# Attention scores of three token blocks gathered behind the value products, products of unequal width side by side

## The diff under test

For pairs n >= 1, parts 1 and 2 become one piece in the place of part 2, behind `attend`. It starts with head 0's block 1 and head 1's block 2, then block 0 of both, and then head 0's block 2 beside head 1's block 1. Part 1's old place and `other_half` stay for pair 0 alone. The piece waits for part 2's turn of `exp_done`, that is for all of the pair before; both signals of `scores_done` are given at its end. ACT's and DVE's streams are as they were.

```diff
@@ scores(n, part)
+                if part == 2 and n:
+                    product(pair, 0, 1)
+                    product(pair, 1, 2)
+                    additions(pair, 0, 1).then_inc(half_scored, 1)
+                    additions(pair, 1, 2)
+                    for x in range(2):
+                        product(pair, x, 0)
+                    for x in range(2):
+                        additions(pair, x, 0)
+                    pe.wait_ge(half_scored, g + 1)
+                    product(pair, 0, 2)
+                    product(pair, 1, 1)
+                    additions(pair, 0, 2).then_inc(scores_done, 1)
+                    additions(pair, 1, 1).then_inc(scores_done, 1)
+                    return
@@ other_half(n)
-                if 0 <= n < len(pairs):
+                if n == 0:
@@ the loop
                 turn(n - 1, 4)
-                scores(n + 1, 1)
                 if n == -1:
+                    scores(0, 1)
                     after_first()
                 attend(n - 1)
                 scores(n + 1, 2)
```

## The program it belongs to

```
for blk in range(s_ // Q_BLOCK):
    q0 = blk * Q_BLOCK
    q1 = q0 + Q_BLOCK
    logits = einsum('bhqd,bhkd->bhqk', q[:, :, q0:q1], k[:, :, :q1]) * scale
    logits = logits + bias                    # forgetting terms or a mask
    logits = where(kpos <= qpos, logits, NEG_INF)
    p = softmax(logits, axis=-1)
    outs.append(einsum('bhqk,bhkd->bhqd', p, v[:, :, :q1]))
```

## Where the time went without the edit

| what | value |
| --- | --- |
| median of 3 runs | 3532.62 us (3531.73 to 3533.25) |
| profiled execution, its own time | 3528.42 us |
| its span | 3526.8 us |
| PE busy | 3389.6 us, 96% of the span |
| DVE, ACT busy | 1836.6 us, 1156.8 us |

### Profiler output for the unedited kernel

One profiled execution on the slowest core, in us unless ns is written; L12 is line 12 of the kernel. 1 busy time (PEld: TensorE's weight loads), 2 busy tenths in 40 slices (PEclk: granted clock), 3 DMA queues, 4 the chain that ended last, 5 costly groups with the idle time before them and its releaser, 6 DMA issues.

```text
span 3526.8 us, 47543 instructions
## 1 busy us (share of the span) xinstructions
PE 3389.6 (96%) x19430; PEld 2754.6 (78%) x19436; DVE 1836.6 (52%) x2634; ACT 1156.8 (33%) x1744; POOL 160.0 (5%) x136
## 2 busy tenths in 40 slices
PE   9999999999999999998899999989999999999999
PEld 7887786788888888777588888756888886578887
DVE  6667546622353234888642236995323369853233
ACT  2222434522242223342342224245222333542222
POOL 0000000000000000000000002220000032100000
PEclk8999999999999999999999999999999999999999
DMA  6555221122222222210022222210222222112222
GB/s 260 182 185 203 85 109 37 67 101 95 96 102 88 101 98 96 93 61 4 22 99 95 96 96 96 72 60 37 88 100 99 101 91 72 37 54 96 95 96 83
DMA packets 47846, 330.29 MB, mean 94 GB/s; under 512 B 5312, under 2 KB 5568, under 8 KB 9280
## 3 DMA queue, kind: packets, MB, share of 16 engines
q1 hardware_dynamic: 41216, 290.09, 22.9%
q0 software_dynamic: 6464, 37.80, 2.9%
HBM read 325.77 MB, written 2.10 MB: 93 GB/s over the span
## 4 chain that ended last, share of the span: by engine, by line
PE 82%; DVE 13%; ACT 3%; issue 1%; DMA 0%; SPq 0%; DVEq 0%; ACTq 0%
PE PS L2156 25%; PE PS L2158 24%; PE PS L2157 24%; DVE WL L2664 2%; DVE A L1168 2%; PE PS L338 1%; DVE M L1167 1%; PE PS L2234 1%; PE PS L413 1%; PE PS L395 1%; ACT WH L2454 1%; PE PS L1513 1%; PE PS L343 1%; DVE A L1159 1%; DVE ATT L495 0%
## 5 line engine op out<-in xcount | busy, mean ns | idle before, releaser
L2664 DVE TENSOR_TENSOR WL<-RAW,WH 128x2048 fp32r<-128x2048 f32 x255 | 593.0, 2326 | 296.1 <-ACT WH L2454 295.5
L2454 ACT ACTIVATE WH<-RAW 128x2048 fp32r<-128x2048 f32 x255 | 486.6, 1908 | 174.8 <-PE PS L2158 161.5
L2156 PE MATMUL PS<-EH,WH 128*128 128x512 f32 (+1 forms) x1408 | 536.0, 381 | 5.2 <-DVE X L2787 3.1
L2158 PE MATMUL PS<-EH,WL 128*128 128x512 f32 (+1 forms) x1408 | 534.8, 380 | 0.0
L2157 PE MATMUL PS<-EL,WH 128*128 128x512 f32 (+1 forms) x1408 | 534.8, 380 | 0.0
L2156 PE MATMUL PS<-HH,WH 128*128 128x512 f32 (+1 forms) x1312 | 505.0, 385 | 22.8 <-issue 13.0
L2157 PE MATMUL PS<-HL,WH 128*128 128x512 f32 (+1 forms) x1312 | 497.7, 379 | 0.0
L2158 PE MATMUL PS<-HH,WL 128*128 128x512 f32 (+1 forms) x1312 | 497.1, 379 | 0.0
L2703 DVE TENSOR_TENSOR A<-SG,PS 128x512 f32 (+1 forms) x132 | 90.8, 688 | 761.5 <-ACT SG L2586 761.5
L2586 ACT ACTIVATE SG<-PS 128x512 f32<-128x512 f32 x132 | 79.1, 599 | 1062.0 <-PE PS L2158 1062.0
L2156 PE MATMUL PS<-WH,AH 128*128 128x512 f32 x1056 | 412.8, 391 | 0.3 <-DVE CV L2890 0.3
(11 more groups left out here) (436 smaller groups left out, 4208.1 us busy)
## 6 DMA issues: line engine op xcount, KB each, us to landing
RAW<-in_w SPq DMA_DIRECT2D x264, 1024.0 KB, 4.8
E<-in_ada POOLq DMA_DIRECT2D x28, 1024.0 KB, 5.0
E<-in_ada SPq DMA_DIRECT2D x4, 1024.0 KB, 11.5
G<-in_ada SPq DMA_DIRECT2D x4, 1024.0 KB, 19.9
X<-in_x SPq DMA_DIRECT2D x1, 2048.0 KB, 13.2
X<-in_xn POOLq DMA_DIRECT2D x1, 2048.0 KB, 11.8
out_x<-A SPq DMA_DIRECT2D x4, 512.0 KB, 2.8
R<-in_row_ffn_post POOLq DMA_DIRECT2D x4, 256.0 KB, 4.6
```

Source lines behind the costliest of these rows:

```text
L2156: nc.tensor.matmul(out, wh, xh, start=start, stop=False)
L2158: return nc.tensor.matmul(out, wl, xh, start=False, stop=stop)
L2454: nc.scalar.activation(PLACE[w][0], RAW[:, w % 2, :], ACT.Copy).then_inc(w_hi, 1)
L2664: nc.vector.tensor_tensor(PLACE[w][1], RAW[:, w % 2, :], PLACE[w][0].bitcast(F32), ALU.subtract).then_inc(w_lo, 1)
```

## Forecast, written ahead of the run

PE bounds fox from pair 1 on and the dsa pairs, DVE the diff pairs, DVE and ACT chains the ends. 0.7 us slower plus 1.6 for clock made 2.3: 3530.7 profiled, median 3534.9 us (+0.07%), range 3527 to 3544.

## Measured

Change in run time: +0.13%.

The changed kernel takes 3537.91 us (median of 20 runs, 3532.57 to 3540.96), the kernel before 3532.55 us in 20 runs on the same chips (3529.25 to 3538.3). The ratio is 1.0013, 95% interval 1.0007 to 1.0019, so 2.5 to 6.7 us slower, middle 4.6. That is inside the 0.2% (7.1 us) that the prediction takes as "the same", and a real loss all the same, since the interval leaves out 1.

A forecast was written before the change was run, and what follows sets the result against it.

The forecast's parts named there:

- Unequal couples: In the piece, a 256-column product beside a 384-column one lasts as long as a 384 couple, 0.85 us to the addition.
- Rival B: Unequal couples run in turn: each piece costs 1.26 us more, kernel +15 to +17 us, 3549 us; chance 0.11.
- The fox piece: Fox pairs: piece takes 4.15 us instead of 4.48, saving 0.33, as a PICK addition is held until the longer neighbour is done.
- (1) The ends: Last pair of each attention: block 1's head-1 half loses its free place in a wait, costing 0.84 us a layer, 0.91 in fox.
- (2) Fox pair 1: The piece waits for exps(0, 2): PE stands 1.9 us, pair 2's block 3 is 0.93 late, fox 1.2 us slower.
- (3) Squares: Dsa iterations with squares: ACT's copy comes late and attend waits, 0.75 us lost twice a layer, 1.5 in all.
- (4) The diff pairs: Attend waits for DVE's copies; layers enter the dsa pairs 0.8 to 0.9 us early in the first, 1.8 in the second.
- The layers' sums: Early entry, piece savings, ends and squares together: first layer 0.2 us slower, second 0.7 faster.
- (5) The clock: Half speed behind fox's new pause, 3 to 10 us long, costs 1.5 to 5 us; more likely than not, 1.6 taken.
- Rival A: The saving goes through, squares and ends costing nothing: at most 6.9 us, 3525.7 us, halfway 3529; chance 0.22 together with D.
- Rival C: Slow clock at several places, the dsa entry among them: +5 to +10 us, 3538 to 3543 us; chance 0.15.
- D: The clock gets better, the 10.46 us of half speed gone: up to 3 us beyond the sum, 3530; chance 0.22 with A.

The follow-up runs named there:

- e7: Changed kernel, with each unequal product of the piece followed by its own additions, so none run side by side; 3558.14 us, ratio 1.0071 to the kernel before.
- e5: Changed kernel, with ACT's squares in the layers moved from ahead of its copies to behind exps(n+1, 0); 3535.16 us, ratio 1.0007 to the kernel before.
- e3: Changed kernel, but fox pair 1 keeps its old order; 3531.02 us, ratio 1.0002 to the kernel before.
- e8: Changed kernel, gathering only in the layers' pairs 1 to 6, with squares behind exps(n+1, 0); 3527.84 us, ratio 0.9990 to the kernel before.
- e4: Changed kernel, with two unused 512-column products filling the pause ahead of fox pair 1's piece; 3532.62 us, ratio 1.0001 to the kernel before.
- e9: Changed kernel, with DVE's copies of the diff pairs moved ahead of the weight split and key choice; 3535.75 us, ratio 1.0012 to the kernel before.
- e2: Changed kernel, gathering in the three later fox pairs alone, layers as before; 3536.36 us, ratio 1.0014 to the kernel before.
- e6: Kernel before, with only fox pair 1's blocks 2 and 0 waiting for exps(0, 2) instead of exps(0, 1); 3537.53 us, ratio 1.0016 to the kernel before.

## Looking back

### Why the prediction was right, and the term that was mis-sized

The forecast was 3534.9 us and "the same", the measured 3537.9, in the range and at the upper end of the likeliest case. The stretches of the profiles let each step be set beside its number.

- **Unequal couples.** 0.85 us to the addition, as taken for the best case. The dsa piece is 2.99 us (3.10 counted). The Trainium skill's page TensorEngine Tiling (Array Packing), section Key Properties, has the tiles independent; the trace agrees: 0.85 us for both, and 1.45 us per piece more in e7, where they are made to follow each other. Rival B is out, and its price was too low: 1.45 a piece and not 1.26.
- **The fox piece** is 4.15 us at full clock, 4.15 counted. But the prediction doesn't show how its 0.33 comes about, and the reason that it gives fits only in part. Head 0's forgetting addition (PICK, 64 rows) is not held: it starts at 596.24, and the last record of head 1's longer product, which stands ahead of it in the program, starts at 596.32. What comes later is the mask addition of 128 rows: at 596.74, 0.85 us after the couple's start (595.89), where behind a lone product it was 0.75 (576.09 to 576.84 in the kernel before). The ends are modelled in these records, so nothing more is built on their order.
- **The saving of a piece** shows in the dsa iterations: 0.52 in one (10.15 to 9.63 in e5, from pair 6's block 3 to pair 7's) and 0.28 in the other (9.19 to 8.91, from pair 5's to pair 6's). The mean is 0.40, counted 0.42.
- **(1) The ends.** e3 gives the sum of ends and pairs 2 and 3 as 0.23, counted 0.25. In the layers no run has the last pair's change alone. But from pair 7's block 3 to the layer's end e5, which has no squares in the way, is 24.07 us against 23.74 before: 0.33 longer, counted 0.84 - 0.42 = 0.42. e8, with the last pair's old order, has 23.85.
- **(2) Fox pair 1.** A pause of 1.78 us was counted as 1.9. Pair 2's block 3 was counted as 0.93 late and is 0.88 late in e4; the whole of fox without slow clock was counted as 1.2 and is 1.08.
- **(3) Squares.** 0.75 a pause counted, 0.77 measured (1.53 for two, by e5), in two iterations of each layer; the place (in the middle of attend) is the one named. Pieces, end and squares together were counted as -1.26 + 0.84 + 1.5 = 1.08 longer behind pair 5's block 3, and it is 1.07 in both layers.
- **(4) The diff pairs.** Attend waits for DVE's copy, 3.85 us in place of 4.08, and the turns of pair 3 are 0.4 us early in the first layer (counted: at the same time) and 1.15 early in the second, 55.08 from the start against 56.23 (counted 1.0). e9 shows the reason: DVE decides, not the pause. This part of the account is the weakest, since the same code took up to 3 us more or less here from profile to profile.
- **The layers' sums.** +0.2 and -0.7 counted, -0.14 and -0.90 measured. At pair 5's block 3 the layers are 1.2 and 2.0 us early (0.9 and 1.8 counted), and 1.07 is lost again behind it. With the scatter of the diff pairs, an agreement to 0.3 us is partly luck; the 1.07 behind the cut is not.
- **(5) The clock.** This is the term that was off: "half speed of 3 to 10 us costs 1.5 to 5 us ... I take the lower end, 1.6". It lasted ten microseconds and cost 4.02 (e4 against the changed kernel), 2.4 more. Mechanism, place and bounds held; taking the lower end had no ground, and no row shows the 1.6, as the one row at hand without cover, 10.46 us, spoke for the upper. With 4.0 in place of 1.6 the sum is 3537.3, beside 3537.9 measured; that it is so near is luck in part, since the three stretches of the profiles account for 4.06 us and the medians differ by 5.4 (4.6 by the ratio).

Rival A fell: the pauses and the fox pair took all of the saving. Its mechanism is not empty, though: with fox left out, the last pair left out and the squares out of the way (e8), some of it comes through. Rival C (half speed in several places, 3538 to 3543 us) can't be told apart by the total, which lies at its edge, but the places speak against it: what the clock cost is the 4.02 us at one place in fox, and behind the 3.85 us pause half speed was there and covered by DVE. D was partly there: the second layer's clock went from 0.93 to 0.98, and its diff pairs end 2.0 us early; but 1.8 of that was counted without it, so little came beyond the sum.

### What to carry to other kernels

Moving work behind a later wait costs the pause, and then the clock: a pause of 1.8 us in a stretch bound by PE cost 0.9 us by itself and 4 by half speed. So look first whether another engine bounds the stretch behind the new wait; if it doesn't, count with a half-speed stretch as long as the trace shows elsewhere, or put work there (e4: two useless products, 4 us). A saving per iteration should be multiplied only by the iterations in which the engine is never idle; here a saving counted as 6.9 us of matmul time came to a loss of 4.6, and the same change kept to the pairs where it pays, with the squares out of its way, came to a gain of 3.5, of which 1.4 (0.7 a layer) shows in both layers alike. And where an engine is 95% busy, taking away the pauses of those that wait for it (5 us in e9) moves them elsewhere. Where lengths scatter, cut the stretch further: behind pair 5's block 3 the profiles agree to 0.02 us, and there each term of the sum could be measured.

### What the runs showed of the hardware

- Half speed behind nearly the same pause lasts differently long: 10 us behind 1.77 to 1.78 us in the changed kernel, e2, e5, e7 and e9, 17 us behind 1.77 us in e6, with PE fully busy in all. Filling the pause kept 1.00 (e4). In the layers pauses of 0.6 to 4 us were followed by none, or by 3.4 to 17 us, and at other places from profile to profile (0.89 against 0.97 in the same code of e5 and the changed kernel). And in e7 3.4 us of half speed came behind 21 us in which PE was busy throughout. So the pause in fox brought half speed in six profiles of six, but half speed also comes without one; what decides its place and length wasn't found.
- Products of unequal width in the two halves of the rows, with a PSUM bank each, overlap wholly: the couple of 256 and 384 columns takes the 0.85 us of a couple of 384.
- Half speed changes the record of the engine's busy time too: PE was busy 92.65 us of the second layer before and 85.81 after, of which seven pieces can explain 2.9 (0.42 each); the rest is clock (0.93 to 0.98). Busy time that falls is no gain by itself.
